# Two kinds of element work moved from VectorE to GpSimd in a one-layer transformer step on eight cores

## The diff under test

The additions to x of the output projections of S and P0 (`finish`) and the normalisation of P1's x (`x_norm`) go from VectorE to GpSimd. On VectorE a `finish` was one instruction; on GpSimd it is two, a scaling of `otmp` in place and an addition. GpSimd's program is in order: the new work stands between the issues of the weight loads, and each of its waits holds what follows. Waits of the other engines on the results go to two new semaphores. The output projection of P1 and the other normalisations stay on VectorE.

```diff
+    def x1_done(g, t):
+        return (x1_dve if g == "P1" else x1_pool).at((g, t))
+    def xnb_done(g, t):
+        return (xnb_pool if g == "P1" else xnb_dve).at((g, t))
...
         def front_h(g):
-                    pe.wait_ge(*xnb_dve.at((g, 3)))
+                    pe.wait_ge(*xnb_done(g, 3))
...
                     if i == 0 and full_before(g):
-                        act.wait_ge(*x1_dve.at((full_before(full_before(g)), 3)) if full_before(full_before(g)) else ln_dve.at((full_before(g), 3, "vn")))
+                        act.wait_ge(*x1_done(full_before(full_before(g)), 3) if full_before(full_before(g)) else ln_dve.at((full_before(g), 3, "vn")))
...
-            if g == "P0":
-                x_norm("P1")
...
                     if half == 0 and t >= 2:
-                        dve.wait_ge(*x1_dve.at((g, t - 2)))
+                        dve.wait_ge(*x1_done(g, t - 2))
...
-                    if half == 0 and t:
+                    if half == 0 and t and g == "P1":
                         finish(t - 1)
...
-            finish(3)
+            if g == "P1":
+                finish(3)
...
+        def x_norm(g):
+            for t in range(4):
+                if t == 0:
+                    pool.wait_ge(*stats_act.at((("x", g), "rstd")))
+                pool.tensor_scalar(out=XNB[g][:, t, :], in0=XF[g][t][:, :], scalar1=stat[:, 4 + t:5 + t], scalar2=None, op0=ALU.mult).then_inc(xnb_pool.mark((g, t)))
+        def finish(g, t):
+            s = SLOT[g] + t
+            o = 40 + 4 * (t % 2)
+            pool.wait_ge(*bank_of("o", g, t, 1).out_dve.at(("o", g, t, 1)))
+            pool.wait_ge(*bank_of("o", g, t, 0).out_dve.at(("o", g, t, 0)))
+            pool.wait_ge(*stats_act.at((("o", g, t), "rstd")))
+            pool.tensor_scalar(out=otmp[t % 2][:, :], in0=otmp[t % 2][:, :], scalar1=stat[:, o + 3:o + 4], scalar2=None, op0=ALU.mult).then_inc(x1_pool.mark(("scaled", g, t)))
+            pool.wait_ge(*x1_in[s].at("x"))
+            pool.wait_ge(*x1_pool.at(("scaled", g, t)))
+            pool.tensor_tensor(out=x1[s][:, :], in0=otmp[t % 2][:, :], in1=x1[s][:, :], op=ALU.add).then_inc(x1_pool.mark((g, t)))
...
+        x_norm("P1")
+        finish("S", 0)
+        finish("S", 1)
         pool.wait_ge(*bank_of("h", "P1", 7).full.at(("h", "P1", 7)))
         w1_dma(0)
+        finish("S", 2)
         pool.wait_ge(*bank_of("lat", "P1", 3).full.at(("lat", "P1", 3)))
         pool.wait_ge(*bank_of("sgu", "P0", 3).full.at(("sgu", "P0", 3)))
         w2_dma(0)
+        finish("S", 3)
...
         w2_dma(1)
+        finish("P0", 0)
+        finish("P0", 1)
         pool.wait_ge(*bank_of("sgu", "P1", 3).out_dve.at(("sgu", "P1", 3)))
         w1_dma(2)
         w2_dma(2)
+        finish("P0", 2)
         pool.wait_ge(*bank_of("o", "P0", 3, 1).full.at(("o", "P0", 3, 1)))
         w1_dma(3)
+        finish("P0", 3)
         pool.wait_ge(*acc_bank("P1", 7).out_dve.at(("acc", "P1", 7)))
         w2_dma(3)
```

More of the change, by code:

```diff
@@ L285, in build_program @@
     x1_dve = sig("x1_dve")
+    x1_pool = sig("x1_pool")
+    xnb_pool = sig("xnb_pool")
     ones_pool = sig("ones_pool")
@@ L1011, in prep_stats @@
                 else:
-                    act.wait_ge(*x1_dve.at(("S", i)))
+                    act.wait_ge(*x1_done("S", i))
                 act.activation(out=xn2[:, i, :], in_=x1[2 * sg + i][:, :], func=AF.Square, accum_out=stat[:, 60 + i:61 + i]).then_inc(prep_act.mark(("ss", sg, i)))
@@ L1462, in finish @@
                 dve.wait_ge(*stats_act.at((("o", g, t), "rstd")))
-                dve.wait_ge(*(xin("P1", t) if g == "P1" else x1_in[s].at("x")))
+                dve.wait_ge(*xin("P1", t))
                 o = 40 + 4 * (t % 2)
@@ L1477, in out_proj @@
                         if g != "S":
-                            dve.wait_ge(*x1_dve.at(({"P0": "S", "P1": "P0"}[g], 3)))
+                            dve.wait_ge(*x1_done({"P0": "S", "P1": "P0"}[g], 3))
                     dve.tensor_tensor(out=otmp[t % 2][:, half * 512:(half + 1) * 512], in0=b.ap, in1=G_a[:, c, half * 512:(half + 1) * 512], op=ALU.mult).then_inc(
                         b.out_dve.mark(("o", g, t, half)))
-                    if half == 0 and t:
+                    if half == 0 and t and g == "P1":
                         finish(t - 1)
```

## What the kernel has to compute

```python
def _layer(x, mod, p, ctx_ckv=None, ctx_kr=None, rope=None):
    shift_a, scale_a, gate_a, shift_f, scale_f, gate_f = mod
    h = _rms(x, p['g_attn_pre']) * (1.0 + scale_a) + shift_a
    proj = h @ p['w_in']                    # latents for q, k, v, and u, v of the gating
    u, v = jax.nn.gelu(proj[..., i2:i3]), jax.nn.gelu(proj[..., i3:])
    ...
    attn = _attend(q, k, val)
    sgu = _sgu(u, v, p['w_sgu'], p['b_sgu'], p['g_sgu'], p['beta_sgu'])
    mix = jnp.concatenate([attn, sgu], axis=-1) @ p['w_o']
    x = x + gate_a * _rms(mix, p['g_attn_post'])
    h = _rms(x, p['g_ffn_pre']) * (1.0 + scale_f) + shift_f
    f = jnp.square(jax.nn.relu(h @ p['w_ff1'])) @ p['w_ff2']
    x = x + gate_f * _rms(f, p['g_ffn_post'])
    return x, ckv, kr
```

## Where the time went without the edit

| | |
|---|---|
| median of 3 runs | 699.15 us |
| profiled execution: time, span of its slowest core (core 0) | 705.61 us, 704.6 us |
| spans of the eight cores | 689.5 to 704.6 us |
| TensorE busy in the span | 585.7 us (83%) |
| VectorE busy | 318.8 us (45%) |
| ScalarE busy | 302.8 us (43%) |
| GpSimd busy | 39.9 us (6%) |
| chain that ended last: TensorE, DMA, VectorE, ScalarE | 63%, 13%, 10%, 5% |

### One profiled run, no edit

The page is one execution under the profiler, slowest core; times in us unless marked ns, Lnnn a source line. Parts: engine busy times, 40 slices in busy tenths (PEclk is TensorE's granted clock), DMA queues, the critical chain, the costliest instruction groups (busy, mean ns, idle before and its releaser), DMA issues.

```text
span 704.6 us, 12939 instructions; the slowest of 8 cores (689.5 to 704.6 us)
## 1 busy us (share of the span) xinstructions
PE 585.7 (83%) x4265; PEld 359.0 (51%) x4265; DVE 318.8 (45%) x703; ACT 302.8 (43%) x640; POOL 39.9 (6%) x84
## 2 busy tenths in 40 slices
PE   0076576876889796896999999999999999999994
PEld 0053242344434453443556666666666667666661
DVE  4845465442447666765453253243234215325223
ACT  4134556757347644655344234234334415423222
POOL 7030010001010000100110000000000000000000
PEclk9999878879989899998999999999999999999998
DMA  7999970598773033274999810001001001001001
GB/s 157 172 167 217 162 184 1 91 129 148 173 122 138 1 61 78 79 163 67 156 171 169 156 60 2 1 4 59 1 0 62 1 1 61 1 1 61 1 1 60
DMA packets 15278, 58.83 MB, mean 83 GB/s; under 512 B 3196, under 2 KB 4976, under 8 KB 11248
## 3 DMA queue, kind: packets, MB, share of 16 engines
q0 software_dynamic: 9504, 48.32, 36.6%
q1 hardware_dynamic: 5712, 9.70, 5.0%
HBM read 86.80 MB, written 6.95 MB: 133 GB/s over the span
## 4 chain that ended last, share of the span: by engine, by line
PE 63%; DMA 13%; DVE 10%; issue 6%; ACT 5%; POOL 1%; DVEq 0%; ACTq 0%; POOLq 0%
PE ps L782 21%; PE ps L768 21%; DMA w_u_bf<-w_u 5%; PE ps L660 5%; DMA w<-w_ff 4%; DMA wmB<-w_mod 4%; PE ps L593 3%; PE ps L459 2%; PE ps L587 2%; PE ps L508 1%; PE ps L702 1%; PE ps L605 1%; DVE otmp L1479 1%; PE ps L719 1%; PE ps L706 1%
## 5 line engine op out<-in xcount | busy, mean ns | idle before, releaser
L768 PE MATMUL ps<-h2T,w 128*128 128x256 bf16 x1536 | 197.0, 274 | 3.5 <-ACT rl L1066 1.4
L782 PE MATMUL ps<-w,hid 128*128 128x512 bf16 x768 | 192.2, 379 | 0.0
L768 PEld LDWEIGHTS ps<-h2T,w 128*128 128x128 bf16 x1536 | 149.8, 98 | 58.8 <-issue 5.8
L1548 DVE TENSOR_TENSOR hid<-rl 128x256 bf16<-128x256 f32 x192 | 80.8, 424 | 183.7 <-ACT rl L1066 176.5
L1066 ACT ACTIVATE rl<-ps 128x256 f32<-128x256 f32 x192 | 73.5, 384 | 191.6 <-PE ps L768 183.2
L782 PEld LDWEIGHTS ps<-w,hid 128*128 128x128 bf16 x768 | 73.5, 98 | 56.2
L1050 ACT ACTIVATE PT<-ps 128x1024 bf16<-128x1024 f32 x56 | 56.1, 1019 | 15.3 <-PE ps L702 14.6
L660 PE MATMUL ps<-w_o_bf,catT 128*128 128x512 bf16 x192 | 49.8, 408 | 1.8 <-DVE otmp L1479 1.2
L660 PEld LDWEIGHTS ps<-w_o_bf,catT 128*128 128x128 bf16 x192 | 19.7, 104 | 23.2 <-issue 7.3
L1479 DVE TENSOR_TENSOR otmp<-ps,G_a 128x512 f32<-128x512 f32 x24 | 16.5, 690 | 31.2 <-ACT junk L999 31.2
L449 PE MATMUL ps<-sT,wmA 128*128 128x2 bf16 x128 | 4.2, 165 | 31.6 <-DMA wmA<-w_mod 15.6
(11 more groups left out here) (259 smaller groups left out, 666.2 us busy)
## 6 DMA issues: line engine op xcount, KB each, us to landing
w<-w_ff POOLq DMA_DIRECT2D x16, 1024.0 KB, 17.7
wmB<-w_mod POOLq DMA_DIRECT2D x8, 1024.0 KB, 11.9
wmA<-w_mod POOLq DMA_DIRECT2D x4, 1024.0 KB, 23.4
xfP<-xp POOLq DMA_DIRECT2D x8, 512.0 KB, 12.2
xfS<-xs POOLq DMA_DIRECT2D x4, 512.0 KB, 10.9
xfO<-xs POOLq DMA_DIRECT2D x4, 512.0 KB, 28.5
w_o_bf<-w_o POOLq DMA_DIRECT2D x1, 2048.0 KB, 17.8
x<-xs POOLq DMA_DIRECT2D x4, 512.0 KB, 10.5
```

The costliest lines, as they stand in the source:

```text
L768: mm = pe.matmul(b.ap[:, 0:256], w1[fc // 4][:, kc, (fc % 4) * 128:(fc % 4 + 1) * 128], h2T[sg % 2][:, kc, :], start=kc == 0, stop=kc == 7)
L782: mm = pe.matmul(b.ap, hid[r][:, i * 128:(i + 1) * 128], w2[fc // 4][:, fc % 4, half * 512:(half + 1) * 512], start=fc == 0, stop=fc == 31)
L1548: dve.tensor_tensor(out=hid[n % NH][:, :], in0=rl[fc % 2][:, :], in1=rl[fc % 2][:, :], op=ALU.mult).then_inc(hid_dve.mark((sg, fc)))
```

## Measured

The kernel now needs 2.1% more time.

The changed kernel takes 714.04 us (median of 4 runs, 713.01 to 714.80) beside 699.05 us before: a ratio of 1.0209, 95% interval 1.0193 to 1.0225. The profiled execution took 714.72 us; its slowest core is core 6. On that core the span was 698.5 us before, so the two profiles are compared on core 6 here.

A forecast was written before the change was run, and what follows sets the result against it. No engine full; small waits between TensorE, ScalarE and VectorE set the order. Of 2.6 us relief about 0.6 stays, normalisation and P0's additions about neutral: 0.6 to 1 us less, 698.3 us, between 694.5 and 702.5.

The forecast's parts named there:

- An iota of 512 elements took 0.59 us: GpSimd's price: 1.2 us for a pass over 1,024 elements, twice that for a two-operand addition, about 3.9 us a tile.
- The normalisation is neutral: Moving P1's normalisation costs nothing: GpSimd needs about 5 us for four tiles while TensorE was waiting for VectorE anyway.
- The relief of VectorE is worth 2.6 us in this stage: In the first stage, two of VectorE's x additions of 1.28 us stand in the chain; removing them saves 2.6 us.
- The last addition of S is done about when it was: Before P1's first gelu, GpSimd finishes at about 275.4 against 274.88, leaving about 0.6 us of the 2.6.
- The additions of P0 are hardly on the chain: In the second stage, P0's additions hardly matter, and the weight issues behind them meet a stream that is already queued.
- The weight stream leaves TensorE waiting 30.36 us: TensorE waits 30.36 us for a feed-forward weight transfer, so what the middle stage takes reaches the end almost whole.
- The strongest way to the other side: GpSimd's passes take twice the estimate: gelu 4 us late, P1's front some 3 us late, about 703 us.

## Looking back

### Why the prediction was wrong

The forecast was 698.3 us, a little faster; the change made the kernel 15 us slower, 714.04 beside 699.05.

**The main cause: two waits of other engines for GpSimd, one after the other, during the attention of P0.** TensorE's transposes of P1's front wait for the normalisation, which takes GpSimd 12.06 us where VectorE took 2.73; and ScalarE's first gelu of P1, which frees the bank for the latents' transposes, waits for the addition of S's fourth tile. On the core compared, TensorE's idle time ahead of the first grew from 0.60 to 6.84 us, ahead of the second from 0.55 (1.78 on another core) to 8.22. With the normalisation alone moved the kernel was 6.9 us slower (ratio 1.0088), with the additions alone 8.5 us (1.0112): together 15.4 us, or 2.00% of the 2.09%, so the two waits account for the loss within the spread of the runs.

Point by point:

- *An iota of 512 elements took 0.59 us, so a pass over 1,024 costs 1.2 us, and one that reads two operands 2.4.* This is the step that failed. The second price was right (2.34 us for most additions); the first was not: scaling by a column took 2.84 us and the normalisation 3.02 a tile, 2.4 to 2.5 times the estimate. An iota reads no tensor, and no row of before bounded an arithmetic pass from above. The nearest one was overlooked: a select that reads and writes 128 elements took GpSimd 0.287 us there, and eight times that, 2.3 us, is an estimate that comes much closer to 2.84 than 1.2 does. A tile's `finish` took 5.3 us (2.84, 0.15 and 2.34) and not 3.9; the fourth tile of S, the one that the gelu waits for, took 5.8. The GPSIMD Engine Reference of the Trainium skill, section 3.1, states 4,497 ns for an addition of 2,048 elements; half of it, 2.25 us, is an estimate for 1,024 that the 2.34 us here nearly agree with.
- *The normalisation is neutral: GpSimd needs 5 us, and TensorE was waiting for VectorE anyway.* The second half was right only up to 5 us. It took 12, and the front's transposes came 7.9 us later (15.4 instead of 7.5 us after the first attention step of P0).
- *The relief of VectorE is worth 2.6 us in this stage.* The mechanism was right, its size too large: with the additions alone moved, the projection of P1 started 1.7 us earlier.
- *The last addition of S is done about when it was, so 0.6 us of the relief stay.* With the additions alone moved the latents' transposes came 4.8 us later (50.1 instead of 45.3). The sum took one tile at a time, at too low a price. GpSimd works on S's third tile for 5.3 us, then on a weight issue, and only then on the fourth: when a cheaper sum on VectorE made the fourth root available 2 us earlier, GpSimd was still occupied, and the latents' transposes came only 0.7 us nearer to P1's projection.
- *The additions of P0 are hardly on the chain, and the weight issues behind them meet a stream that is already queued.* Right in the time: with them alone moved, the ratio was 1.0010 (0.9983 to 1.0038). The relief was there, since TensorE's first feed-forward product started some 2 us sooner after the weight issue, but it was spent on waiting for a weight tile, up to 4.1 us.
- *The weight stream leaves TensorE waiting 30.36 us, so that what the middle stage takes reaches the end almost whole.* The conclusion held, the reading did not. The 30.36 us in the chain of waits are the time of a transfer; TensorE itself waited 0.67 us on core 6 and 1.09 at most on any core. The stream and TensorE were almost level before. After the change TensorE on core 6 was at that point 4.2 us sooner after the weight issue (69.1 instead of 73.3), waited 5.68 us and restarted at the lower of its clock's two levels, 1.2 GHz (granted 0.50 of full speed; eight products in 1.87 us instead of 1.03). Of the 3.1 us that this core lost after the issue, 0.8 are the later end of the transfer and 1.9 the slower restart.
- *The strongest way to the other side: GpSimd's passes take twice the estimate, 703 us.* The direction was right, and for the passes with one operand the multiplier nearly. It had the gelu 4 us late and the front of P1 3 us late and let one delay of 4 us stand for both. The runs showed two delays that add up, 7.9 us at the front and 6.4 more up to the latents' transposes (11.8 us behind P1's projection instead of 5.4).

**A second, smaller cost that the prediction did not have: GpSimd's addition holds VectorE.** VectorE's sum of two columns, 128x1, took 2.26 us instead of 0.15 beside an addition on GpSimd, and both ended together; written as a reduction with one tensor operand it took 0.15 again. With S's fourth tile left on VectorE, this hold kept the latents' transposes 1.1 us late and P1's attention 2.2. In the changed kernel itself it is mostly hidden, since GpSimd is occupied anyway: removing it brought the latents 0.7 us nearer and the time to 711.72 us, a gain that the spread of the runs doesn't show. The SBUF — State Buffer page of the Trainium skill, section "SBUF: two separate sides", states that a GpSimd instruction that reads SBUF and a VectorE instruction with two SBUF inputs exclude each other for the whole instruction. For the addition the traces agree (both ended together); for the scaling they do not, since it held such a product for about its first microsecond (last section).

What stays open: with the normalisation and S's fourth tile back on VectorE and the sum rewritten, the marks from the latents' transposes on were within 1 us of before, and the kernel still took 701.13 us, a ratio of 1.0042. Its three slowest cores in that profile waited 3.3, 1.8 and 2.9 us for a weight tile, as the kernel with P0's additions alone did on some cores. That this is the rest of the difference is argued from the waits, not shown by a run.

### What to carry to other kernels

Price a pass on another engine by a row of the same form on that engine; where there is none, the range has to hold a factor like the 2.5 that separated an iota from a scaling here. An engine that issues transfers in order and idles most of the time is free on average only: ask when its result is wanted, how long the items that come close together queue, and whether its reads hold the engine that was to be relieved. And a transfer's length in a chain of waits is no waiting time; the idle time before the consumer's instruction is.

### What the runs showed of the hardware

- GpSimd's pass with one tensor operand and a column of scalars (2.84 us f32 to f32, 3.02 f32 to bf16, 1,024 elements a partition) is slower than its addition of two tensors (2.34).
- The scaling seems to hold VectorE for its first microsecond only; the real starts are worked out from the length that the instruction has when alone. A VectorE product with two SBUF operands, 0.69 us alone, started at 274.59 beside a scaling that had begun at 274.03 and took 1.10, which puts its real start at 275.00, 0.97 us into the scaling; with the cheaper sum such a product (272.92, 1.62 us) started 0.99 us into another scaling (272.86). The other cores show the same within 0.03 us. The addition holds to its end.
- VectorE's conversion of 128x128 from f32 to bf16, one operand, was held by an addition too: 2.35 us instead of 0.22. And VectorE holds the addition: S's fourth addition began 0.63 us after a VectorE product with two SBUF operands (276.40, 1.22 us) and took 2.79 us instead of 2.34.
- TensorE's granted clock on core 6 was 0.85 of full speed from 225 to 270 us and 0.83 from 270 to 305 after the change, 0.92 and 0.95 before: behind the two waits the matmuls run slower for a while, which is about 1 us between the latents' transposes and the attention of P1 (21.1 instead of 20.0 us, the medians of the cores).
